# Roots of the row norms through rounded high and low parts, and one element fetched across partitions, in a fused encoder layer

**Profile.** The page is one execution under the profiler, slowest core; times in us unless marked ns, Lnnn a source line. Parts: engine busy times, 40 slices in busy tenths (PEclk is TensorE's granted clock), DMA queues, the critical chain, the costliest instruction groups (busy, mean ns, idle before and its releaser), DMA issues.

```text
span 480.8 us, 6397 instructions; the slowest of 8 cores (473.9 to 480.8 us)
## 1 busy us (share of the span) xinstructions
PE 449.0 (93%) x2402; PEld 382.7 (80%) x2402; DVE 321.8 (67%) x416; ACT 259.1 (54%) x353; POOL 32.6 (7%) x58
## 2 busy tenths in 40 slices
PE   6997779989998999999999999999889999999993
PEld 5787558969877888998889979897667888888882
DVE  3726689595888453433653446626898999889894
ACT  3755556463875322322333323425776978877683
POOL 0029400120000000000000000001000000000000
PEclk9999878888888888889999999999999999999998
DMA  8999459486998101020010211549999999999951
GB/s 232 334 335 293 140 147 278 160 253 183 256 312 218 42 4 45 2 87 11 34 45 1 87 45 44 118 161 289 327 354 282 321 338 342 316 333 340 336 178 44
DMA packets 27101, 92.20 MB, mean 192 GB/s; under 512 B 4032, under 2 KB 4544, under 8 KB 27072
## 3 DMA queue, kind: packets, MB, share of 16 engines
q1 hardware_dynamic: 27072, 91.81, 60.2%
HBM read 91.27 MB, written 0.52 MB: 191 GB/s over the span
## 4 chain that ended last, share of the span: by engine, by line
PE 71%; DVE 10%; DMA 3%; POOL 2%; ACT 2%; issue 2%; POOLq 0%; ACTq 0%; DVEq 0%
PE banks L1089 64%; DVE w_lo L827 5%; DMA w_raw<-in_stream_dram 3%; PE banks L1266 3%; PE banks L1112 3%; PE banks L1244 1%; POOL roots_diag L600 1%; DVE v L862 1%; DVE wt_lo L827 1%; ACT w_hi L672 1%; DVE k_scaled L850 1%; POOL pos_raw L634 0%; DVE k_lo L827 0%; ACT v L704 0%; DVE probs L933 0%
## 5 line engine op out<-in xcount | busy, mean ns | idle before, releaser
L827 DVE TENSOR_TENSOR w_lo<-w_raw,w_hi 128x1024 fp32r<-128x1024 f32 x148 | 175.8, 1234 | 13.6 <-ACT w_hi L672 13.1
L672 ACT CAST w_hi<-w_raw 128x1024 fp32r<-128x1024 f32 x148 | 149.2, 1052 | 20.4 <-DMA w_raw<-in_stream_dram 10.5
L1089 PE MATMUL banks<-w_hi,h_hi 128*128 128x256 f32 (+1 forms) x304 | 96.4, 317 | 4.9 <-DVE w_lo L827 4.9
L1089 PE MATMUL banks<-w_lo,h_hi 128*128 128x256 f32 (+1 forms) x304 | 95.3, 314 | 0.0
L1089 PE MATMUL banks<-w_hi,h_lo 128*128 128x256 f32 (+1 forms) x304 | 95.3, 313 | 0.0
L1089 PEld LDWEIGHTS banks<-w_hi,h_hi 128*128 128x128 f32 x304 | 62.2, 205 | 8.4 <-issue 4.5
L1089 PEld LDWEIGHTS banks<-w_hi,h_lo 128*128 128x128 f32 x304 | 62.3, 205 | 2.2
L1089 PEld LDWEIGHTS banks<-w_lo,h_hi 128*128 128x128 f32 x304 | 62.3, 205 | 1.9
L1089 PE MATMUL banks<-h_hi,w_hi 128*128 128x512 f32 x128 | 52.6, 411 | 3.3 <-DVE w_lo L827 3.3
L1089 PE MATMUL banks<-h_hi,w_lo 128*128 128x512 f32 x128 | 51.7, 404 | 0.0
L1089 PE MATMUL banks<-h_lo,w_hi 128*128 128x512 f32 x128 | 51.7, 404 | 0.0
(11 more groups left out here) (214 smaller groups left out, 707.1 us busy)
## 6 DMA issues: line engine op xcount, KB each, us to landing
w_raw<-in_stream_dram SPq DMA_DIRECT2D x148, 512.0 KB, 9.3
x_raw<-in_x_turned_dram SPq DMA_DIRECT2D x8, 512.0 KB, 11.8
x_tile<-in_x_pairs_dram SPq DMA_DIRECT2D x8, 512.0 KB, 14.1
gain_mix<-in_g_mix_dram SPq DMA_DIRECT2D x1, 512.0 KB, 16.6
gate_f<-in_b_branch_gate_dram SPq DMA_DIRECT2D x1, 512.0 KB, 5.8
distance<-const_distance_dram SPq DMA_DIRECT2D x1, 512.0 KB, 4.1
gate_a<-in_b_branch_gate_dram SPq DMA_DIRECT2D x1, 512.0 KB, 8.8
x_own<-in_x_mine_dram SPq DMA_DIRECT2D x1, 512.0 KB, 5.8
```

The lines of the kernel that those rows point to most:

```text
L672: nc.scalar.copy(w_hi_buf[HI_SLOT[i]][:], w_raw[SLOT[i]][:]).then_inc(w_hi, 1)
L827: return nc.vector.tensor_tensor(dst, src, hi.bitcast(F32), ALU.subtract)
L1089: ins = nc.tensor.matmul(out_ap, a, b, start=first and q == 0, stop=last and q == 2)
```

**Timings so far.**

| what | value |
|---|---|
| time, median of 3 runs | 482.93 us |
| the profiled execution | 482.93 us, span of its slowest core 480.8 us |
| spans of the cores | 473.9 to 480.8 us |
| PE busy | 449.0 us (93%) |
| DVE busy | 321.8 us (67%) |
| ACT busy | 259.1 us (54%) |
| POOL busy | 32.6 us (7%) |
| mean granted TensorE clock of the slowest core | 0.927 |

**Task.**

```
h = RMSNorm(x); u = h @ W_in, columns split into [fourier | q | k | v]
F: real part of the orthonormal 2-D DFT over (positions, 128 channels of a group), then @ W_fourier_out
A: differential attention, 8 heads, distance penalty, headwise RMSNorm, then @ W_attn_out
x += (sigmoid gate_F(h) * y_F + sigmoid gate_A(h) * y_A) @ W_o
x += SwiGLU(RMSNorm(x));  x += sigmoid(RMSNorm(x) @ W_pg) * (p @ W_pp);  final RMSNorm
RMSNorm(x) = x * rsqrt(mean(x*x) + 1e-6) * g      # one root for each position
```

**Change tried.** The diagonals of roots are no longer made by GpSimd one tile at a time, and the swap matrices are gone. GpSimd now makes a column of roots in the keys' order (`turned_root`): where two elements change places, SP copies each across partitions with a transfer of 4 bytes (`moved`), and constants (`blend`) choose between kept and moved. VectorE rounds the roots to a high part, takes the low part, and writes both sets of diagonals, each with one 128x1024 product; TensorE makes the row from them in four fp32r matmuls. ScalarE scales `pos` while it casts, VectorE again while it subtracts. Tiles are squared one place earlier among ScalarE's work, a first copy by ScalarE stands at its start, and VectorE and ScalarE take low and high parts of weights, scaled keys and values in another order.

```diff
@@ sync
             sp.dma_start(sign[:], sign_in).then_inc(sign_ld, 16)
+            sp.dma_start(blend[:], blend_in).then_inc(sign_ld, 16)
             sp.dma_start(ident[:], ident_in).then_inc(ident_ld, 16)
-            sp.dma_start(swaps[:], swaps_in).then_inc(swaps_ld, 16)
...
             for j in range(6, RAW_SLOTS):
                 load_chunk(j)
+
+            sp.wait_ge(roots_made, 1)
+            sp.wait_ge(pool_ready, 5)
+            sp.dma_start(moved[MIRROR:MIRROR + 1, 0:1], x_root[0:1, 4:5]).then_inc(moved_in, 16)
+            sp.dma_start(moved[0:1, 1:2], x_root[MIRROR:MIRROR + 1, 0:1]).then_inc(moved_in, 16)
             sp.dma_start(q_scale[:], q_scale_in).then_inc(q_scale_ld, 16)
@@ gpsimd, for b in range(2)
+                nc.gpsimd.tensor_tensor(by_pair(x_root[:], b), by_pair(x_width[:], b), by_pair(neg_halves[:], b),
+                                        ALU.pow).then_inc(roots_made, 1)
                 pool.wait_ge(roots_made, b + 1)
+                if b == 1:
+                    nc.gpsimd.tensor_copy(by_pair(turned_root[:], 1), by_pair(x_root[:], 1)).then_inc(roots_turned, 1)
...
                 if b == 0:
-                    diagonal(roots_diag[:, 0, :], swaps[:, 0, :], 0)
-                    diagonal(roots_diag[:, 4, :], swaps[:, 1, :], 1)
-                    diagonal(crossed[:, 0, :], swaps[:, 2, :], 1)
-                    diagonal(crossed[:, 1, :], swaps[:, 3, :], 0)
-                for t in (1, 5) if b == 0 else (2, 6, 3, 7):
-                    diagonal(roots_diag[:, t, :], ident[:], landed_as(t))
-                if b == 1:
-                    pool.wait_ge(pos_ld, 16)
-                    for j in range(4):
-                        nc.gpsimd.tensor_scalar(pos_raw[:, j, :], pos_raw[:, j, :], x_root[:, 2 * j:2 * j + 1], None,
-                                                ALU.mult).then_inc(pos_scaled, 1)
+
+                    stepped(nc.gpsimd.tensor_tensor(by_pair(kept_root[:], 0), by_pair(x_root[:], 0),
+                                                    by_pair(blend[:, 0, :], 0), ALU.mult))
+                    pool.wait_ge(moved_in, 32)
+                    stepped(nc.gpsimd.tensor_tensor(moved[:], moved[:], blend[:, 1, 0:2], ALU.mult))
+                    stepped(nc.gpsimd.tensor_tensor(by_pair(kept_root[:])[:, :, 0], by_pair(kept_root[:])[:, :, 0],
+                                                    moved[:], ALU.add))
+                    nc.gpsimd.tensor_copy(by_pair(turned_root[:], 0), by_pair(kept_root[:], 0))\
+                        .then_inc(roots_turned, 1)
@@ scalar
+            act.wait_ge(pool_ready, 2)
+            nc.scalar.copy(r_sum[:], neg_halves[:, 0:1])
...
-            for m in range(5):
+            for m in range(6):
                 square_x(m)
             folded_high(0)
-            square_x(5)
+            square_x(6)
             folded_high(1)
-            square_x(6)
             square_x(7)
+            his_until(6)
+            act.wait_ge(pos_ld, 16)
+            act.wait_ge(roots_made, 2)
+            for j in range(4):
+                ins = nc.scalar.activation(pos_hi[:, j, :], pos_raw[:, j, :], ACT.Copy, scale=x_root[:, j:j + 1])
+            ins.then_inc(pos_hid, 1)
             folded_high(2)
             folded_high(3)
-            act.wait_ge(pos_scaled, 4)
-            nc.scalar.copy(pos_hi[:], pos_raw[:]).then_inc(pos_hid, 1)
-            his_until(5)
...
@@ vector
             folded_low(0)
             folded_low(1)
+
+            dve.wait_ge(roots_turned, 2)
+            nc.vector.tensor_copy(root_hi[:], turned_root[:]).then_inc(roots_split, 1)
+            dve.wait_ge(roots_split, 1)
+            lo_part(root_lo[:], turned_root[:], root_hi[:]).then_inc(roots_split, 1)
+            dve.wait_ge(roots_split, 2)
+            dve.wait_ge(ident_ld, 16)
+            for root, diag in ((root_hi, diag_hi), (root_lo, diag_lo)):
+                nc.vector.tensor_tensor(diag[:], ident[:].unsqueeze(1).broadcast_to([P, TT, P]),
+                                        root[:].bitcast(F32).unsqueeze(2).broadcast_to([P, TT, P]), ALU.mult)\
+                    .then_inc(diag_done, 1)
             fold_pair(2)
             fold_pair(3)
+            dve.wait_ge(pos_hid, 1)
+            for j in range(4):
+                ins = nc.vector.scalar_tensor_tensor(pos_lo[:, j, :], pos_raw[:, j, :], x_root[:, j:j + 1],
+                                                     pos_hi[:, j, :].bitcast(F32), ALU.mult, ALU.subtract)
+            ins.then_inc(pos_lod, 1)
             folded_low(2)
             folded_low(3)
-            dve.wait_ge(pos_hid, 1)
-            lo_part(pos_lo[:], pos_raw[:], pos_hi[:]).then_inc(pos_lod, 1)
-            los_until(5)
-            for n, root in enumerate((own_root, far_root)):
-                dve.wait_ge(row_copied, n + 1)
-                nc.vector.tensor_tensor_reduce(crossed[:, n, :], root_row[:, n * HALF:n * HALF + P], ident[:], 1.0, 0.0,
-                                               ALU.mult, ALU.add, root[:]).then_inc(roots_turned, 1)
-            dve.wait_ge(roots_turned, 2)
-            for c in range(2):
-                dve.wait_ge(chunk_done, c + 1)
-                for n in range(2):
-                    scale_keys(c, n, bank(2 * c + n), k_scaleds)
+            los_until(6)
             values_lo(("V", 0, 0))
-            for c in range(2):
-                for n in range(2):
-                    keys_lo(c, n)
+            dve.wait_ge(chunk_done, 2)
+            dve.wait_ge(row_copied, 2)
+            for n in range(2):
+                scale_keys(0, n, bank(n), k_scaleds)
+            los_until(ready_for(USED["H", 1]))
             values_lo(("V", 0, 1))
...                                    # a_nat of both halves, as before
+            for n in range(2):
+                scale_keys(1, n, bank(2 + n), k_scaleds)
...                                    # keys_lo of all four now behind ("U", 0, 0)
@@ tensor, rows_of_roots
-                    nc.tensor.matmul(bank(4 + n, 0, P), ones[:], roots_diag[:, 4 * n, :], start=True, stop=False)
-                    nc.tensor.matmul(bank(4 + n, 0, P), ones[:], crossed[:, n, :], start=False, stop=True)
-                    nc.tensor.matmul(tiles(bank(4 + n, P, HALF)), ones[:], roots_diag[:, 4 * n + 1:4 * n + 4, :],
-                                     start=True, stop=True).then_inc(row_done, 1)
+                    for m, diag in enumerate((diag_hi, diag_lo)):
+                        ins = nc.tensor.matmul(tiles(bank(4 + n)), ones[:], diag[:, 4 * n:4 * n + 4, :], start=m == 0,
+                                               stop=m == 1)
+                    ins.then_inc(row_done, 1)
```

More of the change, by code:

```diff
@@ L241, in encoder_layer @@
                   b_branch_gate, g_ffn, g_ple, g_final, ident_in, chan_in, pos_in, mask_in,
-                  distance_in, q_scale_in, swaps_in, sign_in, out):
+                  distance_in, q_scale_in, sign_in, blend_in, out):
     ctx = ExitStack()
@@ L279, in encoder_layer @@
         q_nat = place("q_nat", 196 * K, [P, D])
[L280 to L283, removed]
+        ones = place("ones", 128 * K, [P, P], F32R)
+        diag_hi = place("diag_hi", 132 * K, [P, TT, P], F32R)
+        diag_lo = place("diag_lo", 136 * K, [P, TT, P], F32R)
         x_squares = [place(f"x_squares{n}", (136 + 4 * n) * K, [P, D]) for n in range(2)]
@@ L335, in encoder_layer @@
         x_mean, x_root, x_width = column("x_mean", TT), column("x_root", TT), column("x_width", TT)
+        turned_root, kept_root = column("turned_root", TT), column("kept_root", TT)
+        moved = column("moved", 2)
+        blend = place("blend", used[0], [P, 2, TT])
+        used[0] += 64
+        root_hi = place("root_hi", used[0], [P, TT], F32R)
+        root_lo = place("root_lo", used[0] + 32, [P, TT], F32R)
+        used[0] += 64
         ratio, signed = column("ratio", 4), column("signed", 4)
-        own_root, far_root = column("own_root", 1), column("far_root", 1)
         gain_dims, sign, neg_halves, halves = (column(n, KT) for n in ("gain_dims", "sign", "neg_halves", "halves"))
@@ L393, in encoder_layer @@
         gain_in, ident_ld, pos_ld = sem("gain_in"), sem("ident_ld"), sem("pos_ld")
-        gain_dims_in, swaps_ld, sign_ld = sem("gain_dims_in"), sem("swaps_ld"), sem("sign_ld")
+        gain_dims_in, sign_ld, moved_in = sem("gain_dims_in"), sem("sign_ld"), sem("moved_in")
         lam_in, q_scale_ld, sub_in = sem("lam_in"), sem("q_scale_ld"), sem("sub_in")
@@ L404, in encoder_layer @@
         shift_done, roots_made, ratios_made = sem("shift_done"), sem("roots_made"), sem("ratios_made")
-        diag_done, pos_scaled, row_done = sem("diag_done"), sem("pos_scaled"), sem("row_done")
+        roots_split, diag_done, row_done = sem("roots_split"), sem("diag_done"), sem("row_done")
         row_copied, roots_turned = sem("row_copied"), sem("roots_turned")
@@ L454, in encoder_layer, with by_pair @@
         gates = (gate_f, gate_a)
-        def landed_as(t):
```

(101 more changed lines are left out.)

**Estimate beforehand.** TensorE bounds the kernel, starving at the opening; 5 to 6 us of possible gain turn into sums 3 to 4 us late, mostly given back, first Fourier product 0 to 2 us late: 483.5 us, range 476 to 489.

**Outcome.** Run time went up by 0.98%.

| | before | changed |
|---|---|---|
| time, median of 12 runs each | 481.59 us | 485.86 us |
| ratio of the undisturbed runs | | 1.0098, 95% interval 1.0058 to 1.0139 |

The kernel became about 1% slower. The profiled execution of the changed kernel took 497.83 us because of cores 6 and 7 (spans 495.6 and 493.3 us), so all its rows are, where nothing else is said, from core 5 (span 481.1 us), the core whose rows stand above for the kernel before.

What follows compares the result with a forecast made beforehand.

Steps and rivals of the forecast that it cites:

- a late landing that outweighs what the change saves: At the opening: 4-byte transfers behind queued weights land at 48 to 51 us; sums start 3 to 4 us later.
- that rest at 5 to 6 us: At the opening: with roots as early as before, about 43.5 us, sums start near 50 us, gaining 5 to 6 us.
- Expected landing at 48 to 51 us: Two 4-byte transfers between the halves of the roots, issued at about 34 us behind queued weights, land at 48 to 51 us.
- Expected start of the position sums 3 to 4 us late: Second half of roots near 51.5 us, diagonals near 54.5, low part of pos near 58; sums 3 to 4 us later.
- Expected first Fourier product 0 to 2 us late: After the sums: prepared weights and the missing 2.8 us wait give most back; first Fourier product starts 0 to 2 us later.
- The old stop of 2.8 us for a weight: Before the change, a low part of a weight came 2.8 us late at 65.07 us; preparing two more chunks ahead removes it.
- the rest of the program is unchanged and shifts with the first Fourier product: Behind the first Fourier product: the program is unchanged and shifts with that product's start, expected 0 to 2 us later.
- The serial order in GpSimd: GpSimd waits for two 4-byte transfers between the first and second half of the roots; second half made near 51.5 us.

**Why the prediction was right, and which of its steps missed.**

The forecast was 483.5 us (476 to 489), 0.6 us above the 482.93 us then known for the kernel before; the kernel took 485.86 us against 481.59, 4.3 us more, ratio 1.0098. The mechanism was the one named, a late landing that outweighs what the change saves. Two terms were too small and one delay was not foreseen, and the width of the range covers that.

**The main cause is the landing of two 4-byte transfers.** The changed kernel copies two roots across partitions with transfers that SP issues behind several megabytes of loads already in its queue. The later one was issued at 35.0 us and landed 15.4 us later, while the core moved 276 GB/s, which makes some 4 MB; GpSimd, and behind it the diagonals, the row of roots and the position sums of the DFT, waited for it. With the same two transfers issued by ScalarE on its own, empty queue they landed in 5.7 us and the kernel took 475.9 us, ratio 0.9873 to the kernel before (interval 0.9789 to 0.9957), about 10 us below the changed kernel. With only the two transfers and the wait for them added to the kernel before, the cores of the die that kept its usual clock took 9 us more. So the rest of the change is worth about 6 us (481.95 to 475.9), and the wait costs about 10. The forecast had priced that rest at 5 to 6 us, with sums that start near 50 us if nothing is late; with ScalarE's queue they started at 49.6 to 51.0 us. That the landing is the cause is shown by these runs.

**Expected landing at 48 to 51 us: held.** It was taken from the 18.7 us of a 4 KB transfer issued at 32.9 us on the same queue in the kernel before. The eight cores went on between 48.7 and 51.8 us. The reading was right that the place in the queue, and not the size, sets the time.

**Expected start of the position sums 3 to 4 us late: 5.2 us** (60.00 against 54.76 on core 5). The miss was there at the roots: their second half was ready at 52.7 us instead of 51.5, as the data landed late in the range and GpSimd needed 2.3 us behind it, and that 1.2 us went through to the diagonals (55.7 instead of 54.5) and to the low part of the position matrix (59.3 instead of 58). Then ScalarE's copy of the row, which the sums wait for, stood behind its last cast of the folded x and ended its first half at 59.87 us. The lower clock did not delay this start, but it made the sums longer, and the forecast had no term for that: TensorE, idle for 5.3 and then 2.1 us, had a granted clock of 0.50 between 56 and 60 us and 0.66 between 60 and 68. The first eight matmuls of the sums started 0.43 us apart and the next ones 0.26, at clock 0.81; in the kernel before most of them started 0.23 apart, at clock 1.00. The sums took 7.9 us instead of 5.8.

**Expected first Fourier product 0 to 2 us late: 3.2 us** (75.22 against 72.04 us). The idea was right that prepared weights give back much: the delay was 5.2 us at the start of the sums, 7.4 us at their end (67.86 against 60.51), and 3.2 us here. The old stop of 2.8 us for a weight was gone, and with it about 1 us that the six matmuls behind it had lost at the lower clock (0.43 us apart instead of 0.26).

**The forecast said that the rest of the program is unchanged and shifts with the first Fourier product: wrong.** The change also moved the low and high parts of the first keys behind the first Fourier weights, where they stand ahead of a weight that TensorE needs. TensorE stood for 1.87 us, until 84.46 us, for VectorE, and the first transposition of the Fourier columns came 5.5 us late instead of 3.2. With the keys' parts moved behind that transposition's start the stop went, the transposition came at 88.57 instead of 90.85 us, and the kernel took 482.4 us, ratio 1.0015 (0.9986 to 1.0044). On cores 1 to 3 of the changed kernel a stretch at the lower clock followed the stop, and it cost about 4 us there instead of 2. The stop is also in the kernel with the transfers on ScalarE's queue (1.9 to 2.3 us near 73 us); the two edits were not run together.

**The serial order in GpSimd**, which the forecast named as the place of the wait, was the smaller part: with the second half of the roots made before the wait, the sums started at 57.39 us, 2.6 us earlier than in the changed kernel, and the ratio was 1.0020 (0.9991 to 1.0049) instead of 1.0098.

**Why 5.5 us at 90 us became 4.3 us at the end** was not tested; the traces speak for the clock and for one late weight. On core 5 the delay nearly vanished: it was 5.5 us at 174 us, 0.5 us at 250, and the spans were 480.8 and 481.1 us. The windows of both kernels on core 5, before first (stretch, length, busy time and count of each engine, granted clock, DMA share, GB/s):

```profile
180.00:200.00 20.00, 19.78 (x137) 18.52 (x136) 10.05 (x21) 7.10 (x14) 0.75 (x2) 0.81 0.08 27
200.00:220.00 20.00, 20.00 (x129) 18.95 (x128) 6.07 (x10) 4.18 (x7) 0.00 (x0) 0.81 0.18 53
```

```profile
180.00:200.00 20.00, 19.49 (x140) 17.77 (x140) 11.59 (x24) 7.89 (x15) 0.75 (x2) 0.99 0.09 27
200.00:220.00 20.00, 20.00 (x149) 19.04 (x147) 7.99 (x14) 5.60 (x12) 0.00 (x0) 1.00 0.18 53
```

The stretch at 0.81 ended near 220 us before and near 180 us in the changed kernel; it also began later before, as from 20 to 50 us the granted clock of this core was 1.00 and in the changed kernel 0.81 to 0.85. On core 0 the stretch ended in the same place in both profiles. There the delay was 5.6 us at the first transposition of the Fourier columns and still at 175 us, and 4.7 us at 189 us: work that is late ran behind the end of the stretch, at the full clock. It stayed at 4.7 us until 425 us. Between 442 and 447 us TensorE stood twice for VectorE in the kernel before, which had waited for weights that landed late, and in the changed kernel it did not; that took off another 0.9 us, and the spans differ by 3.7 us (474.7 and 478.4). Which cores begin that stretch early or late differs from core to core within one execution of the kernel before; no run here tells what sets it.

**What to carry to other kernels.**

Do not price a transfer by its size alone: 4 bytes took 15.4 us behind a loaded queue and 5.7 us on an empty one, with the DMA engines equally full. Price it by the nearest transfer in the same queue at the same moment (4 KB, 18.7 us), and put a transfer that something waits for on a queue that is empty. Make whatever doesn't need the late data before the wait. Work moved off the opening goes somewhere else in the same engine's order; look at what stands right behind its new place, since the next weight may wait for it, and look at more than one core: the same stop of 1.87 us cost about 2 us on some cores and about 4 on others.

**What the runs showed that was not expected.**

GpSimd's tiny operations became five times longer under VectorE's new diagonals. Timelines on core 5: VectorE and GpSimd in the changed kernel, then GpSimd in the kernel with the second half of the roots made before the wait:

```profile
53.35 1.22 DVE L906 TENSOR_TENSOR diag_hi<-ident,root_hi 128x1024 fp32r<-128x1024 f32 x1
54.49 1.22 DVE L906 TENSOR_TENSOR diag_lo<-ident,root_lo 128x1024 fp32r<-128x1024 f32 x1
```

```profile
53.65 0.98 POOL L626 TENSOR_TENSOR signed<-signed,sign 128x2 f32<-128x2 f32 x1
54.71 1.06 POOL L627 TENSOR_TENSOR ratio<-signed,x_root 128x2 f32<-128x2 f32 x1
```

```profile
41.73 0.20 POOL L626 TENSOR_TENSOR signed<-signed,sign 128x2 f32<-128x2 f32 x1
42.00 0.20 POOL L627 TENSOR_TENSOR ratio<-signed,x_root 128x2 f32<-128x2 f32 x1
```

The same two operations take 0.98 and 1.06 us while VectorE writes the two 128x1024 diagonals (53.35 to 55.7 us), and 0.20 us each when it does not. The Trainium skill, page "SBUF — State Buffer", section "Who interferes with whom", says that a VectorE instruction with two inputs in SBUF contends with a GpSimd instruction that reads SBUF, and that the port pair the two share is locked by one of them at a time. This trace agrees: each of the two operations ends within 0.1 us of the end of a diagonal (54.6 and 55.8 us against 54.6 and 55.7). Here it cost nearly nothing: the fold that needs the ratio started at 55.80 us, right behind the second diagonal.

The other surprise is how much the place of the stretch at a granted clock of 0.81 differs between cores of one execution: in the kernel before it ended near 180 us on core 0 and near 220 us on cores 2 to 5, with spans of 474.7 us against 478.7 to 480.8 us. It began earlier on core 0, too: from 20 to 40 us the clock was 0.82 there and 1.00 on cores 2 to 5. The Trainium skill, page "TensorE: Matmul & The Clock Gate", section "Seeing it yourself", tells of a limiter that takes a whole die to 13/16 of the clock (0.81), and holds it while the load lasts. The value agrees. The rest does not, and the measurement decides: cores 0 and 2 are of one die and left 0.81 about 40 us apart, and both ran at 1.00 from 240 to 320 us with TensorE busy for 78.5 and 79.0 of the 80 us.
